# Eighteen of 31 convolution taps as ScalarE products with wide VectorE adds, rotary halves read from PSUM, and folded squares

## The edit

Eighteen of the 31 taps are no longer accumulated by VectorE in blocks of 256. ScalarE multiplies the shifted input by the tap's weight, four activations of 256 columns into one of four buffers of 1024 columns in `gates`, one position ahead; VectorE adds the buffer to `cz` in one instruction. From the 13th such product on, only the last two buffers are used. The other 13 taps stay as they were, spread over positions 2 to 18 by two tables, and the layer norm's mean, squares and root come one position later. The rotary of q and k reads the projection's bank directly, each half of the partitions taking the other half; ScalarE's copy to `qk` and TensorE's product with a swap matrix go, and half of the sine table has its sign turned. The squares of two norms are added up by VectorE ahead of TensorE's column sums. Left out below are constants, names of semaphores and the swap matrix itself.

```diff
@@ -65,7 +65,7 @@
 AX = mybir.AxisListType.X
 
 
-DVE_LINKS = 44
...
@@ -86,8 +86,39 @@
 
 
 
-TAP_ORDER = [(w, k) for pair in ((0, 1), (2, 3)) for w in range(TAPS) for k in pair]
-TAP_STEPS = [4] * 2 + [12] * 3 + [8] * 4 + [8] * 6
+WIDE_AT = {4: 1, 5: 1, 6: 1, 7: 1, 8: 2, 9: 2, 10: 2, 11: 2, 12: 2, 13: 2, 14: 2}
+WIDES = sum(WIDE_AT.values())
+NARROW_AT = {2: 4, 3: 4, 4: 2, 5: 2, 6: 2, 7: 2, 8: 3, 9: 3, 10: 3, 11: 3, 12: 3, 13: 1, 14: 3, 15: 5, 16: 7, 17: 2, 18: 3}
+NARROW_ORDER = [(w, k) for pair in ((0, 1), (2, 3)) for w in (0, 1) for k in pair] + [
+    (w, k) for w in range(2, TAPS - WIDES) for k in range(CB)]
+
+
+def conv_steps():
+
+    steps, narrow, wide = {}, iter(NARROW_ORDER), iter(range(WIDES))
+    last, n = {}, 0
+    for u in sorted(set(WIDE_AT) | set(NARROW_AT)):
+        steps[u] = []
+        for _ in range(NARROW_AT.get(u, 0)):
+            w, k = next(narrow)
+            steps[u].append((w, k, last.get(k, 0)))
+            n += 1
+            last[k] = n
+        for _ in range(WIDE_AT.get(u, 0)):
+            i = next(wide)
+            steps[u].append((TAPS - WIDES + i, None, max(last.values())))
+            n += 1
+            last = dict.fromkeys(range(CB), n)
+    return steps, n
+
+
+CONV_STEPS, CONV_OPS = conv_steps()
+ADDED_AT = [n + 1 for n, (w, k, _) in enumerate(step for u in sorted(CONV_STEPS) for step in CONV_STEPS[u]) if k is None]
+
+
+def wide_buffer(i):
+
+    return i % 4 if i < 12 else 2 + i % 2
 
 
...
@@ -414,11 +444,6 @@
                     else:
                         project(c, A, H_O, 4, CB, first=2 * (c == CH_XO))
 
-                    if CH_K <= c < CH_K + 4:
-
-                        i = c - CH_K
-                        pe.wait_ge(s["qk_raw"], l * 4 + i + 1)
-                        mm(M[i][:], swap, qk[:, i * 512:(i + 1) * 512], start=True, stop=True).then_inc(s["swapped"], 1)
                     if c == 12:
 
 
@@ -446,19 +471,27 @@
                         m.then_inc(s["r_norm_sum"], 1)
                     if c == 18:
 
-                        pe.wait_ge(s["conv_tap"], (l + 1) * (TAPS * CB))
-                        column_sum(M[0][:, 0:S], cz, CB).then_inc(s["ln_mean"], 1)
-
                         pe.wait_ge(s["r_inverse"], l + 1)
                         for h in range(HEADS):
                             m = mm(M[2 + h // 2][:, (h % 2) * S:(h % 2 + 1) * S], ident[:, 32 * h:32 * h + 1].broadcast_to([P, P]),
                                    r_rms, start=True, stop=True)
                         m.then_inc(s["r_factor"], 1)
                     if c == 19:
-                        pe.wait_ge(s["ln_squares"], l + 1)
-                        column_sum(M[1][:, 0:S], tmp, CB).then_inc(s["ln_var"], 1)
-                    if CH_MIX < c <= CH_MIX + 3:
-                        norm_sum(M[2][:, 0:S], l * 3 + 1, (c - CH_MIX - 1,) if c < CH_MIX + 3 else (2, 3))
+
+                        pe.wait_ge(s["conv_tap"], (l + 1) * CONV_OPS)
+                        column_sum(M[0][:, 0:S], cz, CB).then_inc(s["ln_mean"], 1)
+                    if c == 20:
+                        pe.wait_ge(s["ln_folded"], l + 1)
+                        column_sum(M[1][:, 0:S], tmp, 2).then_inc(s["ln_var"], 1)
+                    if c == CH_MIX + 3:
+
+                        pe.wait_ge(s["mix_squares_added"], l * 2 + 2)
+                        for k in (0, 1):
+                            mm(M[2][:, 0:S], ones, tmp[:, k * S:(k + 1) * S], start=k == 0, stop=False)
+                        pe.wait_ge(s["squares"], (l * 3 + 1) * 4 + 4)
+                        for k in (6, 7):
+                            m = mm(M[2][:, 0:S], ones, tmp[:, k * S:(k + 1) * S], start=False, stop=k == 7)
+                        m.then_inc(s["norm_sum"], 1)
                     if c == CH_XQ + 1:
 
 
@@ -730,12 +763,14 @@
 
             load_table(ACT.Sin)
             act.wait_ge(s["angle"], 1)
-            activate(sin[:], gates[:, 256:512], ACT.Sin)
+            activate(sin[0:P // 2], gates[0:P // 2, 256:512], ACT.Sin, scale=-1.0)
+            activate(sin[P // 2:P], gates[P // 2:P, 256:512], ACT.Sin)
             activate(cos[:], gates[:, 512:768], ACT.Sin).then_inc(s["sin_done"], 1)
             pairs_done = counter(act)
             for l in range(depth):
                 pairs = act.snap(pairs_done)
                 steps_done = act.snap(pairs // UNROLL)
+                wides = 0
                 table[0] = None
 
                 def round_chunk(c, steps, first=l * DENSE):
@@ -760,13 +795,6 @@
 
                         i = u - 1
                         round_piece(l, H_MEMN + i, b_hi[:, i * 1024:(i + 1) * 1024], qk[:, i * 1024:(i + 1) * 1024])
-                    if CH_Q <= u < CH_V:
-                        i = u - CH_Q
-                        if i == 0:
-                            act.wait_ge(s["part_split"], l * PIECES + H_MEMN + 2)
-                        copy(qk[:, i * 512:(i + 1) * 512], src[:]).then_inc(s["qk_raw"], 1)
-                        act.wait_ge(s["qk_raw"], l * 4 + i + 1)
-                        act.sem_inc(free, 1)
                     if CH_V <= u < CH_SG:
 
                         i = u - CH_V
@@ -777,6 +805,10 @@
                         if i == 0:
                             act.wait_ge(s["z_made"], l * 2 + 2)
                         activate(sg[:, i * 512:(i + 1) * 512], src[:], ACT.Silu).then_inc(free, 1)
+                    if u == CH_G:
+                        act.wait_ge(s["conv_tap"], l * CONV_OPS + ADDED_AT[9])
+                    if u == CH_G + 4:
+                        act.wait_ge(s["conv_tap"], l * CONV_OPS + ADDED_AT[WIDES - 1])
                     if CH_G <= u < CH_XK[0]:
                         i = u - CH_G
                         for k in range(2):
@@ -808,8 +840,27 @@
                         load_table(ACT.Exp)
                     if u == CH_XO:
                         load_table(ACT.Sqrt)
+                    if u == 20:
+                        act.wait_ge(s["ln_var"], l + 1)
+                        root(rstd[:], M[1][:, 0:S], 2.0).then_inc(s["ln_root"], 1)
+                        load_table(ACT.Silu)
                     if u < CH_XO:
                         round_chunk(c, steps_done)
+                    if u + 1 in WIDE_AT:
+
+                        if u + 1 == min(WIDE_AT):
+                            act.wait_ge(s["z_made"], l * 2 + 2)
+                        for _ in range(WIDE_AT[u + 1]):
+                            i = wides
+                            same = [j for j in range(i) if wide_buffer(j) == wide_buffer(i)]
+                            if same:
+                                act.wait_ge(s["conv_tap"], l * CONV_OPS + ADDED_AT[same[-1]])
+                            w = TAPS - WIDES + i
+                            for k in range(CB):
+                                m = activate(gates[:, wide_buffer(i) * 1024 + k * S:wide_buffer(i) * 1024 + (k + 1) * S],
+                                             zp[:, k * ZW + w:k * ZW + w + S], ACT.Copy, scale=vcol(l, V_TAP + w * CB + k))
+                            m.then_inc(s["tap_product"], 1)
+                            wides += 1
                     if u == 15:
                         for i in range(2):
                             act.wait_ge(s["r_sum"], l * HEADS + 2 * i + 2)
@@ -821,15 +872,11 @@
                         load_table(ACT.Sqrt)
                         act.wait_ge(s["r_norm_sum"], l + 1)
                         root(r_rms, M[2][:, 0:S], 2.0).then_inc(s["r_root"], 1)
-                    if u == 18:
+                    if u == 19:
                         act.wait_ge(s["ln_centred"], l + 1)
 
                         activate(tmp[:, 0:1024], cz[:], ACT.Square, scale=(2 * CB * P) ** -0.5).then_inc(s["ln_squares"], 1)
-                    if u == 19:
                         load_table(ACT.Sqrt)
-                        act.wait_ge(s["ln_var"], l + 1)
-                        root(rstd[:], M[1][:, 0:S], 2.0).then_inc(s["ln_root"], 1)
-                        load_table(ACT.Silu)
                         round_piece(l, H_R, a_hi[:, 0:1024], r[:])
                     if u == 20:
                         act.wait_ge(s["ln_scaled"], l + 1)
...
@@ -1029,6 +1075,13 @@
                     dve.wait_ge(s["squares"], (l * 3 + 2) * 4 + i + 1)
                     ve.tensor_tensor(tmp[:, 0:512], tmp[:, 0:512], tmp[:, i * 512:(i + 1) * 512], ALU.add).then_inc(s["squares_added"], 1)
                     dve.wait_ge(s["squares_added"], l * 2 + i)
+
+                def add_mix_squares(i):
+
+                    dve.wait_ge(s["squares"], (l * 3 + 1) * 4 + i + 1)
+                    ve.tensor_tensor(tmp[:, 0:512], tmp[:, 0:512], tmp[:, i * 512:(i + 1) * 512], ALU.add
+                                     ).then_inc(s["mix_squares_added"], 1)
+                    dve.wait_ge(s["mix_squares_added"], l * 2 + i)
 
                 def scale_quarter(i):
 
@@ -1068,16 +1121,19 @@
                         m.then_inc(s["z_made"], 1)
```

(74 more changed lines are left out.)

## The computation

```python
for l in range(2):
    h = rmsnorm(x, norm_mix_g[l])
    u = h @ w_in[l]                       # q, k, v, silu gate (512 each), conv a, g (512 each), 2 x 1024 gates
    q, k = rotary(u_q), rotary(u_k)       # [t1*cos - t2*sin, t2*cos + t1*sin], halves of 64 features
    r = retention(q, k, v)                # per head, causal, decayed
    r = r * rsqrt(mean(r*r) + eps) * ret_norm_g[l] * silu(u_gate)
    z = a * sigmoid(g)                    # 256 x 512
    z = depthwise_conv(z, conv_w[l], taps=31) + conv_b[l]
    z = silu(layernorm(z))                # mean, mean square of the centred z
    x = x + (g_ret * (r @ w_ret_out[l]) + g_conv * (z @ w_conv_out[l])) @ w_mix_out[l]
    x = x + cross_attention(rmsnorm(x), rmsnorm(mem))
    x = x + grouped_moe(rmsnorm(x))
```

## Baseline

| what | before |
|---|---|
| time, median of 3 | 1123.11 us |
| profiled execution | 1122.95 us, span 1121.0 us |
| TensorE products (PE) busy | 1071.0 us, 96% |
| VectorE (DVE) busy | 964.1 us, 86% |
| ScalarE (ACT) busy | 765.3 us, 68% |
| stretch 84 to 112 us | PE 28.00, DVE 27.93, ACT 13.90 us busy of 28 |
| stretch 112 to 140 us | PE 28.00, DVE 28.00, ACT 15.68 us busy of 28 |
| stretch 140 to 168 us | PE 27.24, DVE 19.62, ACT 17.89 us busy of 28 |

### Its profile

The page is one execution under the profiler, slowest core; times in us unless marked ns, Lnnn a source line. Parts: engine busy times, 40 slices in busy tenths (PEclk is TensorE's granted clock), DMA queues, the critical chain, the costliest instruction groups (busy, mean ns, idle before and its releaser), DMA issues.

```text
span 1121.0 us, 17903 instructions
## 1 busy us (share of the span) xinstructions
PE 1071.0 (96%) x6706; PEld 957.0 (85%) x6708; DVE 964.1 (86%) x1093; ACT 765.3 (68%) x843; POOL 0.2 (0%) x4
## 2 busy tenths in 40 slices
PE   5999999999999999999999999999989999999997
PEld 5999999988887787878789999998878878778786
DVE  6999977565799999999958998766658999999997
ACT  5634563554798888989744444645558898988884
POOL 0000000000000000000000000000000000000000
PEclk9999999999899999999999999999989999999999
DMA  9644445442599999999825453544319999999991
GB/s 381 245 152 165 160 133 184 153 145 76 213 388 371 382 372 391 398 387 372 361 75 189 153 176 124 170 172 153 109 41 350 397 396 379 376 381 379 384 398 43
DMA packets 40385, 287.88 MB, mean 257 GB/s; under 512 B 4480, under 2 KB 4736, under 8 KB 5632
## 3 DMA queue, kind: packets, MB, share of 16 engines
q1 hardware_dynamic: 40320, 287.00, 67.3%
HBM read 285.93 MB, written 1.05 MB: 256 GB/s over the span
## 4 chain that ended last, share of the span: by engine, by line
PE 76%; ACT 14%; DVE 5%; issue 3%; DMA 1%; ACTq 0%; SPq 0%; DVEq 0%
PE bank L375 11%; PE bank L377 10%; PE bank L376 10%; PE bank L620 9%; PE bank L621 8%; ACT whi L678 8%; PE bank L599 5%; PE bank L550 3%; PE bank L542 3%; PE bank L633 3%; PE bank L634 3%; ACT gates L678 2%; ACT L690 1%; PE bank L392 1%; PE bank L391 1%
## 5 line engine op out<-in xcount | busy, mean ns | idle before, releaser
L955 DVE TENSOR_TENSOR wlo<-raw,whi 128x2048 fp32r<-128x2048 f32 x268 | 603.6, 2286 | 66.7 <-ACT whi L678 65.2
L678 ACT ACTIVATE whi<-raw 128x2048 fp32r<-128x2048 f32 x268 | 508.5, 1914 | 75.0 <-PE bank L377 37.3
L375 PE MATMUL bank<-a_hi,whi 128*128 128x256 f32 x960 | 277.2, 289 | 5.6 <-DVE a_lo L955 5.4
L376 PE MATMUL bank<-a_lo,whi 128*128 128x256 f32 x960 | 272.2, 284 | 0.0
L377 PE MATMUL bank<-a_hi,wlo 128*128 128x256 f32 x960 | 272.2, 284 | 0.0
L375 PEld LDWEIGHTS bank<-a_hi,whi 128*128 128x128 f32 x960 | 184.2, 192 | 9.6 <-issue 4.5
L376 PEld LDWEIGHTS bank<-a_lo,whi 128*128 128x128 f32 x960 | 184.4, 192 | 1.2 <-issue 1.0
L377 PEld LDWEIGHTS bank<-a_hi,wlo 128*128 128x128 f32 x960 | 184.3, 192 | 0.0
L633 PE MATMUL bank<-whi,b_lo 128*128 128x512 f32 x256 | 109.8, 429 | 0.1
L634 PE MATMUL bank<-wlo,b_lo 128*128 128x512 f32 x256 | 100.6, 393 | 0.0
L1166 DVE SCALAR_TENSOR_TENSOR cz<-zp,vec,cz 128x256 f32<-128x256 f32 x240 | 97.7, 478 | 0.0
(11 more groups left out here) (212 smaller groups left out, 1642.1 us busy)
## 6 DMA issues: line engine op xcount, KB each, us to landing
raw<-experts_in SPq DMA_DIRECT2D x192, 1024.0 KB, 7.0
raw<-dense_in SPq DMA_DIRECT2D x76, 1024.0 KB, 5.0
qk<-mem_in SPq DMA_DIRECT2D x2, 1024.0 KB, 10.0
xT<-x_in SPq DMA_DIRECT2D x1, 1024.0 KB, 5.0
out<-tmp SPq DMA_DIRECT2D x4, 256.0 KB, 2.5
const<-constants_in SPq DMA_DIRECT2D x1, 730.5 KB, 6.3
const<-constants_in SPq DMA_DIRECT2D x1, 512.0 KB, 17.3
vec<-vectors_in SPq DMA_DIRECT2D x1, 282.0 KB, 6.6
```

The lines of the kernel that those rows point to most:

```text
L375: mm(out, hi[:, w], src[0][:, x], start=k == 0, stop=False)
L376: mm(out, hi[:, w], src[1][:, x], start=False, stop=False)
L678: return activate(out, src, ACT.Copy)
L955: return ve.tensor_tensor(out, src, hi.bitcast(F32), ALU.subtract)
```

## Measured

New time over old: 1.0123, so slower.

The changed kernel takes 1137.37 us (median of 4 runs, 1135.82 to 1138.38) against 1123.20 us before: 1.0123 times the time, with a 95% interval of 1.0111 to 1.0135. It is 14.2 us slower; the profiled execution of it has a span of 1136.6 us against 1121.0 us.

A forecast was written before the change was run, and what follows sets the result against it. The prediction took TensorE to set the pace in the changed stretch; 9 to 10 us lost against 5.5 us won per layer made it 8 us slower in all, 1131 us, with a range of 1115 to 1141 us.

The forecast's parts named there:

- TensorE sets the pace, and 5.5 us of its work go per layer, 11 us in all.: In the changed stretch TensorE loses four swaps (3.4 us), column sums (1.2 us net) and two variance-sum blocks (0.86 us) per layer.
- The instructions' durations.: Narrow tap about 0.41 us, wide add about 1.2, ScalarE product about 0.42; one turn 10.8 us, plus one 1.3 us table load.
- the three slow turns: From product 12 on, two buffers left: three chunks at 10.8 us each against TensorE's 5.74 us, plus a 1.3 us table load.
- VectorE is relieved by some 6 us per layer.: VectorE loses 72 narrow taps of about 0.41 us and gains 18 adds of about 1.2 us and four half rotations.
- TensorE waits 6 to 9 us behind chunk 16 for the retention's squares.: ScalarE reaches the retention squares of chunk 15 late; TensorE, wanting them behind chunk 16, waits some 6 to 9 us.
- About 2 us more where TensorE wants the last tap and the convolution's piece.: Further TensorE loss of about 2 us, where it wants the last tap and the convolution's piece.
- 9 to 10 us lost per layer.: Total loss per layer put at 9 to 10 us, against 5.5 us won: 8 us slower in all.
- The way to the other side: VectorE's lag at chunk 11 is small, slow turns fit three chunks' slack, 11 us stay saved: 1113 us; chance of faster 0.28.

## Review

### Why the prediction was right, and where it missed

The main cause of the slowdown is a cycle of waits between ScalarE and VectorE: from the 13th wide product on only two buffers are left, so a product waits for an add of the same position, that add stands in VectorE's order behind the split of a chunk, and the split waits for the rounding that ScalarE does between its products. With four of the last six products put elsewhere (`r`, the two halves of `qk` and another quarter of `gates`), the same work and one wait more, the kernel took 1113.17 us instead of 1137.37 us. That is 24.2 us, more than the whole loss of 14.2 us; against the kernel before, which took 1123.48 us beside it, the change without the cycle is worth 10.3 us.

Both engines take their work in program order, and that is what closes the cycle. The trace shows it: the gate activation of chunk 12, whose projection was done ahead of 96.0 us, began at 108.48 us, behind products that waited for an add until 103.86 us. The Trainium skill, "TensorE: Matmul & The Clock Gate", section "Architectural detail: the array is 16× 32×32, not 1× 128×128", states the same as a rule: the queues of ScalarE and VectorE are strict FIFO. The trace agrees with it.

The gaps ahead of ScalarE's products were 5.65, 4.88 and 4.08 us at three positions in a row. The Trainium skill, "Perfetto Trace Analysis", section "Optimization Strategy", says that a gap which repeats on the engine that should be saturated can mean too little room for the next tile; here the gaps were gone when four products got room elsewhere, so the trace agrees on the cause, though the gaps stood on ScalarE, which was busy for 72% of the span.

Point by point:

- *TensorE sets the pace, and 5.5 us of its work go per layer, 11 us in all.* Right: without the cycle the kernel ended 10.3 us ahead of the one before (1113.17 against 1123.48 us).
- *The instructions' durations.* Right: a wide add 1.23 us (forecast 1.2), a product 0.42 us, one turn of the cycle with three taps and a table load 12.15 us (forecast 10.8 and 1.3 us). The next turn took 9.90 us, as its position has one narrow tap and not three. Counted from one rounding of ScalarE to the next, the three slow turns took 12.9, 10.7 and 9.9 us, 33.5 us in all (forecast three times 10.8 us and 1.3 us, 33.7 us), and 18.6 us with the products put elsewhere.
- *VectorE is relieved by some 6 us per layer.* Too much. In the first layer the taps went from 50.4 us (48.9 us of narrow taps and 1.5 us of first taps) to about 44 us, but eight half rotations of 0.69 us stand where four whole ones of 0.69 us stood, and three additions of 0.68 us, which fold the squares of the norms, were not counted; over the whole kernel VectorE's busy time fell from 964.1 to 962.1 us. No part of the loss hung on it, as the kernel with the products put elsewhere does the same work on VectorE. What the wide adds are worth is seen without them: with all taps narrow and the rest of the change kept, the kernel took 1120.17 us, held up by VectorE.
- *TensorE waits 6 to 9 us behind chunk 16 for the retention's squares.* The wait itself is a little less, 11.1 us in two layers, 5.5 us each; what the late squares cost is more, as the next points show.
- *About 2 us more where TensorE wants the last tap and the convolution's piece.* Wrong place. The wait for the last tap is 0.7 us a layer, and as much in the kernel without the cycle (1.4 us in two layers). What was missing is the wait for the masked scores behind chunk 15, 5.5 us in two layers: VectorE masks only after the wide adds of position 12, which the cycle had made late, so masking ended at 119.4 us while chunk 15's projection had ended by 116.1 us.
- *9 to 10 us lost per layer.* This is the term that was too small. The runs give (24.2 us)/2 = 12.1 us per layer. From the first product of the scores to that of the squares' sum the changed kernel's first layer takes 135.3 - 96.0 = 39.3 us, and with the products put elsewhere 126.9 - 98.6 = 28.3 us: 11.0 us more, of which 3.4 and 5.5 us are the waits for the masked scores and for the squares. From there to the next small product of TensorE it is 151.5 - 135.3 = 16.2 us against 140.1 - 126.9 = 13.2 us: 3.0 us more without a wait. In the second layer the same stretches are 9.7 and 2.9 us longer. (The four make 26.6 us and not 24.2, as in the profiled executions the changed kernel came to its first scores 2.6 us sooner.) So the late squares cost 9.7 to 11.0 us a layer where 6 to 9 had been put, and the 3 us behind them, at half the full clock for the most part, were not in the sum.
- *The clock.* After each of the two waits the granted clock stood at 0.5, the 1.2 GHz level, for a few microseconds. The Trainium skill has the two levels and the rule that activity releases the throttle in "TensorE: Matmul & The Clock Gate", section "What's actually happening"; the traces agree, with 0.50 after idle waits and 1.00 where the waits were filled. Kept at the full 2.4 GHz by extra products in the waits, the kernel took 1134.92 us, only 2.45 us less. In the trace of that run the stretch up to the squares' sum is as long as in the changed kernel (some 39.3 us in the first layer), and the one behind it takes 13.5 us in each layer, 2.7 and 2.6 us less; of that 0.7 us a layer goes again in a longer wait for the last tap.
- *The way to the other side*, that the three slow turns fit into the slack of three chunks, did not come: the turns took 33.5 us, three chunks take TensorE 17.2 us, and VectorE was behind before the first of them (its split at position 11 began at 99.03 us, when TensorE had done chunk 12 by 96.0 us).

The measured 1137.37 us against the forecast of 1131 us is therefore a loss of 24 us where 19 us had been summed, against a saving that came out as expected. That the sum came as near is in part luck: how three turns of 10.8 us become a wait of 6 to 9 us had not been worked out, and 2 us were put at a wait that cost nothing more than without the cycle.

### What to carry to other kernels

When work moves to another engine through shared buffers, follow the wait for a free buffer once around: if the engine that frees it must first do something that waits for the engine that fills it, one turn costs the sum of both engines' work, 9.9 to 12.2 us here where each engine alone needed about 6 us. Count the buffers so that a producer one step ahead never waits for a consumer of the same step; tiles that are idle in that stretch will do, and the repair can be a change of addresses alone. An engine that is 72% busy over the span says nothing on this; its idle time ahead of the new instructions does, by what ended it.

### What the runs showed of the hardware

- After TensorE had idled 3.4 us and later 5.5 us in this stretch, the granted clock was down to 0.50 in the windows 122 to 124 us and 136 to 140 us, the 1.2 GHz level. The eight products of the squares' sum started over 3.1 us there (135.3 to 138.4 us), and over 1.5 us (126.9 to 128.4 us) at a granted clock of 1.00 in the kernel with four products put elsewhere.
- VectorE's rotation of half the partitions (64x512) took 688 ns, and the product over all 128 partitions with the same 512 columns 692 ns: the rotation's product, split into two by partitions, cost twice as much.
- Scaling 256 columns by a column of weights cost ScalarE 0.42 us (30.0 us for 72), in the same program where it took 1.91 us for 2048 columns: four separate blocks of 256 cost 1.7 us, nearly the price of 2048.
